# An earlier order for the first third of a hybrid-encoder kernel, and another order for four late weight splits

### Which function is being tuned?

```python
h = rms_norm(x, g_norm) * (1.0 + scale) + shift        # shift, scale, gate: c_silu @ ada_w + ada_b
proj = h @ w_in
qa, ka, va, ga, qb, kb, vb, gb, za, zm = split_columns(proj)
ya = swa_sink_attention(qa, ka, va, sinks) * silu(ga)
log_alpha = log_sigmoid(za @ w_alpha + b_alpha) / 16.0            # za has 16 columns
ob = gla_chunk_causal(qb, kb, vb, log_alpha)           # needs kb and log_alpha of all earlier tokens
yb = rms_norm(ob, g_head) * silu(gb)
merged = sigmoid(zm_a) * (ya @ w_br_a) + sigmoid(zm_b) * (yb @ w_br_b)
out = rms_norm(x + gate * (merged @ w_out), final_g)
```

### Which lines change?

Early part. The loads of row blocks 1 and 2 move ahead of later modulation tiles. `turn(1)` goes to the two banks that `c_silu` has left, so it no longer waits for block 0's copy. The keys of blocks 0 and 1 advance in alternating pieces as their weights come. Block 2's keys run whole before the first shift product, and the shift products are spread between the keys of blocks 3 and 4. When `kz_row` is there, VectorE reads the 16 low-rank columns of blocks 0 and 1 first (`low_rank_read`), and the 256 key columns after them. VectorE tells TensorE of block 0's decayed keys before block 1's are done (`kd_first`). The high and low parts of the key weights, and ScalarE's squares, take other places in their queues.

Late part. Four quarter splits move by a step or so: one to beside branch product 2, one to beside 3, and the fourth quarter of the first output panel from beside the first output product to beside branch product 15. VectorE may split after the first as well as the second product of a merge.

```diff
+    def turn_bank(s, half):
+        return g_acc[half if s == 1 else 2 + half]
...
-            which = {3: (0, 1), 5: (2,), 7: (3,), 11: (0,), 13: (1,), 15: (2,)}.get(n, ())
+            which = {2: (0,), 3: (1,), 5: (2,), 7: (3,), 11: (0,), 13: (1,), 15: (2, 3)}.get(n, ())
         elif n == 0:
-            panel, which = P_BR[1], (3, 4, 5, 6, 7)
+            panel, which = P_BR[1], (4, 5, 6, 7)
...
             rows(0)
+            rows(1)
             ada(ada_scale, 1, scale_loaded, 2)
             ada(ada_scale, 1, scale_loaded, 3)
             ada(ada_scale, 1, scale_loaded, 4)
-            rows(1)
+            rows(2)
             ada(ada_shift, 0, shift_loaded, 0)
-            rows(2)
...
             def za_transpose(p):
-                pe.wait_ge(kz_ready, 2 * p + 2)
                 if p == 0:
                     pe.wait_ge(kzrow_ready, 1)
+                    pe.wait_ge(za_first, 2)
                 else:
+                    pe.wait_ge(kz_ready, 2 * p + 2)
...
             turn(0)
+            turn(1)
             keys(0, range(0, 4))
-            turn(1)
-            keys(0, range(4, KB))
             keys(1, range(0, 4))
+            keys(0, (4, 5))
+            keys(1, (4, 5))
             turn(2)
-            keys(1, range(4, KB))
-            keys(2, range(0, 4))
-            key_shift(range(0, 4))
+            keys(0, (6, 7))
+            keys(1, (6, 7))
+            keys(2)
+            key_shift((0, 1))
             turn(3)
-            keys(2, range(4, KB))
-            keys(3, range(0, 4))
+            key_shift((2, 3))
+            keys(3)
             key_shift((4, 5))
-            keys(3, range(4, KB))
-            key_shift((6, 7))
-            keys(4, range(0, 4))
+            key_shift((6,))
+            keys(4, (0, 1))
+            key_shift((7,))
+            keys(4, (2, 3))
             za_transpose(0)
-            keys(4, range(4, KB))
+            keys(4, (4, 5))
             pe.wait_ge(consts_loaded, 16 * CONSTS)
             pe.wait_ge(masks_ready, 1)
             decay_logits(0)
+            keys(4, (6, 7))
             keys(5, range(0, 6))
             decay_sums(0)
-            keys(5, range(6, KB))
+            keys(5, (6, 7))
...
+            def low_rank_read(s):
+                dve.wait_ge(acc_full, s + 1)
+                V.scalar_tensor_tensor(kz_of(s)[:, 256:KZ], key_bank(s)[:, 256:KZ], rs[:, s:s + 1], kz_row[:, 256:KZ], ALU.mult, ALU.add).then_inc(za_first, 1)
...
             dve.wait_ge(kzrow_ready, 1)
-            for s in range(TURNED):
-                keys_read(s)
+            low_rank_read(0)
+            low_rank_read(1)
+            keys_read(0)
+            keys_read(1)
             low_rank(0)
+            keys_read(2)
+            keys_read(3)
             log_decay(0)
+            weighted_keys(0)
             rms_pair(2)
             keys_read(4)
-            weighted_keys(0)
             low_rank(1)
+            cols_low(6)
             keys_read(5)
-            cols_low(6)
...
                        ).then_inc(frees(names_[0]), 1)
+                splits(names_[0])
...
+            square(4)
             low_rank_high(0)
-            square(4)
             log_terms(0)
+            log_decay_high(0)
             square(5)
-            log_decay_high(0)
             seed_pair(2)
+            weights(0)
             cols_high(6)
-            weights(0)
```

More of the change, by code:

```diff
@@ L275, in build @@
     names = """first_loaded consts_loaded dist_loaded wkz_loaded xo_loaded final_loaded res_loaded stored
-        tanh_c c_two_ready c_full_row c_ready turned plain_ready wkz_scaled scale_summed shift_summed gate_summed gscale_ready shift_ready wkz_hi_ready wkz_ready kzrow_full kzrow_ready
+        tanh_c c_two_ready c_full_row c_ready turned plain_ready wkz_scaled za_first kd_first scale_summed shift_summed gate_summed gscale_ready shift_ready wkz_hi_ready wkz_ready kzrow_full kzrow_ready
         masks_ready gate_full gate_row_ready
@@ L289, in build @@
     (first_loaded, consts_loaded, dist_loaded, wkz_loaded, xo_loaded, final_loaded, res_loaded, stored,
-     tanh_c, c_two_ready, c_full_row, c_ready, turned, plain_ready, wkz_scaled, scale_summed, shift_summed, gate_summed, gscale_ready, shift_ready, wkz_hi_ready, wkz_ready, kzrow_full, kzrow_ready,
+     tanh_c, c_two_ready, c_full_row, c_ready, turned, plain_ready, wkz_scaled, za_first, kd_first, scale_summed, shift_summed, gate_summed, gscale_ready, shift_ready, wkz_hi_ready, wkz_ready, kzrow_full, kzrow_ready,
      masks_ready, gate_full, gate_row_ready,
@@ L587, in turn @@
                 pe.wait_ge(*rows_landed(s))
-                if s:
-                    pe.wait_ge(plain_ready, s)
+                if s == 1:
+                    pe.wait_ge(c_ready, 2)
+                elif s:
+                    pe.wait_ge(plain_ready, s - 1 if s == 2 else s)
                 for k in range(KB):
-                    last = nc.tensor.transpose(g_acc[2 + k // 4][:, (k % 4) * P:(k % 4 + 1) * P], rows_of(s)[:, k * P:(k + 1) * P], ident)
+                    last = nc.tensor.transpose(turn_bank(s, k // 4)[:, (k % 4) * P:(k % 4 + 1) * P], rows_of(s)[:, k * P:(k + 1) * P], ident)
                 last.then_inc(turned, 1)
@@ L649, in outer @@
                 pe.wait_ge(*rows_landed(s))
-                if i == 0:
+                if s == 0:
+                    pe.wait_ge(kd_first, 1)
+                elif i == 0 or p == 0:
                     pe.wait_ge(kd_ready, p + 1)
@@ L653, in outer @@
                     a = slice(hp * P, (hp + 1) * P)
-                    if s == 0:
-                        pe.wait_ge(kz_ready, TURNED + hp)
-                    for half in range(2):
+                    for half in (1, 0) if s == 0 and hp else (0, 1):
+                        if s == 0:
+                            pe.wait_ge(kz_ready, TURNED + (hp and not half))
                         b = slice(half * 512, (half + 1) * 512)
@@ L1090, in _ @@
             scale_of(1)
-            key_weights_low(0)
-            key_weights_low(1)
             scale_of(2)
@@ L1095, in _ @@
             scale_of(4)
+            key_weights_low(0)
+            key_weights_low(1)
             shift_of(0)
@@ L1111, in keys_read @@
                 dve.wait_ge(acc_full, s + 1)
-                V.scalar_tensor_tensor(kz_of(s), key_bank(s)[:, :KZ], rs[:, s:s + 1], kz_row[:], ALU.mult, ALU.add).then_inc(kz_ready, 1)
+                n = 256 if s < 2 else KZ
+                V.scalar_tensor_tensor(kz_of(s)[:, :n], key_bank(s)[:, :n], rs[:, s:s + 1], kz_row[:, :n], ALU.mult, ALU.add).then_inc(kz_ready, 1)
+            def low_rank_read(s):
+                dve.wait_ge(acc_full, s + 1)
+                V.scalar_tensor_tensor(kz_of(s)[:, 256:KZ], key_bank(s)[:, 256:KZ], rs[:, s:s + 1], kz_row[:, 256:KZ], ALU.mult, ALU.add).then_inc(za_first, 1)
             def low_rank(p):
@@ L1138, in weighted_keys @@
                     last = V.scalar_tensor_tensor(kd_of(p)[:, i, :], kz_of(s)[:, 0:256], rs[:, s:s + 1], weight[:, i, :], ALU.mult, ALU.mult)
+                    if s == 0:
+                        last.then_inc(kd_first, 1)
                 last.then_inc(kd_ready, 1)
@@ L1441, in _ @@
             gate_output(1)
+            splits(("zm", 2))
             normalise_output()
-            for n in range(2, 16):
+            for n in range(3, 16):
                 splits(("zm", n))
@@ L1495, in turned_cols @@
                 for half in range(2):
-                    last = A(cols_raw_of(s)[:, half * 512:(half + 1) * 512], g_acc[2 + half][:], ACT.Copy)
+                    last = A(cols_raw_of(s)[:, half * 512:(half + 1) * 512], turn_bank(s, half)[:], ACT.Copy)
                 last.then_inc(plain_ready, 1)
@@ L1599, in _ @@
             turned_cols(0)
+            turned_cols(1)
+            square(1)
             key_weights_high(0)
@@ L1603, in _ @@
             key_weights(3)
-            turned_cols(1)
             key_weights(4)
-            square(1)
+            turned_cols(2)
+            square(2)
             for i in range(2, len(ADA_TILES)):
                 key_weights_high(i)
-            turned_cols(2)
             low_rank_weights()
-            square(2)
             seed_pair(0)
@@ L1796, in _ @@
             for n in range(KB):
+                if n == 0:
+                    splits(("br", 2))
+                if n == KB - 1:
+                    splits(("br", 15))
                 act.wait_ge(m_plain, n + 1)
                 A(m_hi[:, n, :], tmp[:, n % 2, :NT], ACT.Copy).then_inc(m_hi_ready, 1)
-                if n + 1 < KB:
+                if n + 1 < KB - 1:
                     splits(("br", 2 * n + 3))
```

### What did one profiled run look like?

The page is one execution under the profiler, slowest core; times in us unless marked ns, Lnnn a source line. Parts: engine busy times, 40 slices in busy tenths (PEclk is TensorE's granted clock), DMA queues, the critical chain, the costliest instruction groups (busy, mean ns, idle before and its releaser), DMA issues.

```text
span 334.6 us, 5081 instructions; the slowest of 8 cores (332.4 to 334.6 us)
## 1 busy us (share of the span) xinstructions
PE 306.3 (92%) x1942; PEld 254.1 (76%) x1942; DVE 212.4 (63%) x448; ACT 170.7 (51%) x335; POOL 29.2 (9%) x31
## 2 busy tenths in 40 slices
PE   3079898999999999999999999999999999999991
PEld 3048686676667666668998878988999999897891
DVE  1648584664689797964567776837754615756834
ACT  2256718766476664634543856445544534526422
POOL 0000000000000000000000013000000000665132
PEclk9757999999999999999999999999999999999997
DMA  6999989449676799000618240266075365976103
GB/s 172 313 325 320 319 295 300 157 118 315 215 225 228 212 284 322 0 2 0 205 48 253 80 174 0 69 201 237 8 246 163 107 236 140 304 248 189 64 0 125
DMA packets 16843, 60.37 MB, mean 180 GB/s; under 512 B 1922, under 2 KB 2612, under 8 KB 16564
## 3 DMA queue, kind: packets, MB, share of 16 engines
q1 hardware_dynamic: 16260, 58.68, 55.0%
q10 hardware_dynamic: 560, 1.38, 1.4%
HBM read 59.00 MB, written 1.05 MB: 179 GB/s over the span
## 4 chain that ended last, share of the span: by engine, by line
PE 76%; DMA 8%; DVE 6%; SPq 5%; ACT 2%; issue 1%; POOL 1%; POOLq 0%; DVEq 0%
PE bank L540 17%; PE bank L542 17%; PE bank L541 17%; PE bank L659 12%; DMA ada_shift<-in_ada_t 5%; PE bank L569 3%; DMA gate_tiles<-in_ada_t 2%; SPq L424 2%; DVE w_lo L1167 2%; SPq L451 1%; PE bank L767 1%; PE bank L642 1%; SPq L412 1%; PE bank L598 1%; PE bank L794 1%
## 5 line engine op out<-in xcount | busy, mean ns | idle before, releaser
L1167 DVE TENSOR_TENSOR w_lo<-w_raw,w_hi 128x1024 fp32r<-128x1024 f32 x52 | 62.9, 1239 | 31.2 <-ACT w_hi L1532 30.9
L540 PE MATMUL bank<-h_hi,w_hi 128*128 128x256 f32 (+1 forms) x192 | 56.3, 293 | 0.3 <-DVE w_lo L1167 0.3
L1532 ACT ACTIVATE w_hi<-w_raw 128x1024 fp32r<-128x1024 f32 x52 | 53.1, 1053 | 4.6 <-DMA w_raw<-in_w_panels 4.4
L542 PE MATMUL bank<-h_hi,w_lo 128*128 128x256 f32 (+1 forms) x192 | 54.7, 285 | 0.0
L541 PE MATMUL bank<-h_lo,w_hi 128*128 128x256 f32 (+1 forms) x192 | 54.7, 285 | 0.0
L540 PEld LDWEIGHTS bank<-h_hi,w_hi 128*128 128x128 f32 x192 | 36.7, 191 | 1.3 <-issue 0.8
L541 PEld LDWEIGHTS bank<-h_lo,w_hi 128*128 128x128 f32 x192 | 36.7, 191 | 0.3 <-issue 0.2
L542 PEld LDWEIGHTS bank<-h_hi,w_lo 128*128 128x128 f32 x192 | 36.7, 191 | 0.0
L659 PE MATMUL bank<-xr_raw,kd 128*128 128x512 f32 x64 | 28.9, 594 | 0.6 <-issue 0.5
L569 PE MATMUL bank<-wkz_plain,xt_raw 128*128 128x272 f32 x80 | 22.7, 436 | 1.2 <-ACT xt_raw L1496 1.2
L505 POOL TENSOR_TENSOR gt_lo<-gt_plain,gt_hi 128x512 fp32r<-128x512 f32 x4 | 5.7, 1417 | 202.0 <-ACT gt_hi L1691 202.0
(11 more groups left out here) (253 smaller groups left out, 680.6 us busy)
## 6 DMA issues: line engine op xcount, KB each, us to landing
w_raw<-in_w_panels SPq DMA_DIRECT2D x52, 512.0 KB, 6.8
xr_raw<-in_x_rows SPq DMA_DIRECT2D x12, 512.0 KB, 12.4
xt_raw<-in_x_cols SPq DMA_DIRECT2D x9, 512.0 KB, 9.3
gate_tiles<-in_ada_t SPq DMA_DIRECT2D x8, 512.0 KB, 7.8
ada_shift<-in_ada_t SPq DMA_DIRECT2D x3, 1024.0 KB, 18.4
ada_scale<-in_ada_t SPq DMA_DIRECT2D x2, 1024.0 KB, 14.2
xt_raw_more<-in_x_cols SPq DMA_DIRECT2D x3, 512.0 KB, 6.3
h_raw<-in_x_own SPq DMA_DIRECT2D x1, 1280.0 KB, 8.3
```

The lines of the kernel that those rows point to most:

```text
L540: mm(o, a_hi, b_hi, start=start, stop=False)
L542: return mm(o, a_lo, b_hi, start=False, stop=stop)
L1167: V.tensor_tensor(w_lo[:, r], w_raw[:, r], w_hi[:, r].bitcast(F32), ALU.subtract).then_inc(w_ready, 1)
L1532: A(w_hi[:, q % RING], w_raw[:, q % RING], ACT.Copy).then_inc(w_hi_ready, 1)
```

### How fast was the old version?

| what | value |
|---|---|
| median of 3 runs | 336.71 us (336.63 to 337.19) |
| the profiled execution: its own time | 336.37 us |
| its span on the slowest core (core 1) | 334.6 us (332.4 to 334.6 over the cores) |
| TensorE busy with matmuls | 306.3 us, 92% of the span |
| VectorE, ScalarE busy | 212.4 us (63%), 170.7 us (51%) |
| chain that ended last | TensorE 76%, DMA 8%, VectorE 6%, SyncE's issues 5%, ScalarE 2% |

### What was expected?

The prediction took TensorE to bound the kernel from about 57 us on, with modulation's arrival and reduction pacing it until 47 us. Its sum was 336.7 - 2.8 (early part) - 0.5 (late splits) = 333.4 us, range 331.6 to 335.6.

### Did it help?

The edit cost 4.5% of the run time.

| | before | changed |
|---|---|---|
| median | 336.67 us (336.44 to 337.19, 4 runs) | 351.69 us (351.2 to 353.17, 4 runs) |
| ratio | 1 | 1.0446 (95% interval 1.0411 to 1.048) |
| slowest core's span in the profile | 334.6 us | 349.4 us |
| mean granted clock, over the cores | 0.967 to 0.997 | 0.895 to 0.995 |

What follows compares the result with a forecast made beforehand.

Steps and rivals of the forecast that it cites:

- TensorE sets the end from about 57 us on: From the first decay sum to the end: TensorE bounds the kernel, so whatever that sum gains should reach the end.
- moving block 1's transposes early fills idle time for free: Before 20 us: block 1's early transposes fill an idle stretch and no longer stand between half-clock keys.
- The forecast of a slower ending: New TensorE idle gaps at 35 to 47 us bring back the half clock, costing about 5 us: 338.5 us; slower 0.08.
- The early gain of 2.8 us: Ahead of the scan: the first decay sum begins at about 54.2 us instead of 56.8; the scan keeps 2.8 us.
- The late splits, 0.5 us: Moved late splits remove the 0.8 us bank wait and perhaps part of the 0.7 us one; counted as 0.5 us.

### Why was the prediction wrong?

**The main cause.** The new order makes TensorE go from rest through two blocks of transposes straight into key products on real data, mostly at the full rate. In all six executions one to three pairs of cores then had a mean granted clock near 0.9; in the profiled one four cores fell to 0.81 at 25 to 26 us and came back to 1.00 at 185 to 186 us. No row of the profile of before shows 0.81. The slowest core took 349.4 us; the same core took 330.7 us with nothing but block 1's transposes moved back behind block 0's first keys. So the low clock costs some 19 us, and the rest of the change gains about 3.6 us: 332.8 us against 336.4 us before. Put into the kernel before by themselves, the first steps gave 355.7 us against 335.8 us on the same chip, with affected cores in six of six executions against none of seven. That the early part of the order sets off the low clock is shown by this pair. That the place of block 1's transposes decides it is less firm, because that run was on another chip than the one with the first steps by themselves, and the changed kernel's chip isn't on record.

**That TensorE sets the end from about 57 us on: right.** It is why a low clock costs so much. On the slowest core TensorE was busy for 144.94 of 145 us between 40 and 185 us, and nothing could absorb slower matmuls.

**That moving block 1's transposes early fills idle time for free: this is the step that failed.** The reasoning counted durations and idle time, took the full clock behind them as given, and put the cost of the move at nothing; it cost some 19 us. The half-rate keys (8 in 4.00 us) and the rests beside them looked like waste in the profile of before. With them in place 25 of 27 executions had no core with a mean clock under 0.96, and none of four did with the rest of the change added; without them all six had at least one such pair.

**The forecast of a slower ending: the clock was the right subject, the mechanism was another.** It named a fall to the half level because TensorE would idle between 35 and 47 us, at 338.5 us. The rows show 0.81 instead of 0.5, falling at 25 to 26 us under nearly unbroken work. With zeros in the keys of blocks 0 and 1, and TensorE just as busy, the kernel took 332.3 us and no core fell to 0.81. The feared fall exists, but is cheap: in that run two cores read 0.50 for about 3 us after waits of 2.9 and 2.6 us for block 3's rows, and the execution took 331.7 us. The chance of 0.08 was far too low. The forecast also had the half level end at 25 us; core 1 in fact held it until 29.3 us.

**The early gain of 2.8 us: too large.** The first decay sum was forecast for 54.2 us instead of 56.8; on core 1 it began at 56.62 us. The first outer product, which follows it, began 3.1 us earlier than before on core 0 (55.27 instead of 58.36 us), 0.6 us earlier on core 1, the slowest before (58.84 instead of 59.44), and in between on the others. With block 1's transposes back, the last core to reach it did so at 57.94 us instead of 59.55, so 1.6 us earlier. Core 1's ScalarE shows a part of the reason. The square of block 4's rows was put ahead of the low-rank high part, and those rows had not landed:

```profile
48.03 0.40 ACT L1644 ACTIVATE kz_row<-bank 128x272 f32<-128x272 f32 x1 [7.46 <-PE bank L604]
49.90 1.06 ACT L1538 ACTIVATE squares<-xr_raw 128x1024 f32<-128x1024 f32 x1 [1.47 <-DMA xr_raw<-in_x_rows]
50.96 0.36 ACT L1585 ACTIVATE zaT<-bank 16x256 fp32r<-16x256 f32 x1
```

TensorE then waited 1.66 us for the low-rank columns, against 0.79 us on core 0. Block 3's rows were late on core 1 as well, by 1.65 us. The forecast took one moment for all cores, where loads reach the cores at different times.

**The late splits, 0.5 us: too small.** From 60 us on core 1 waited 0.8 us for a bank and 1.0 us for split weights before; what is left of the two is one line of its waits, the second here (total, times, longest):

```profile
PE bank L540 <- DVE w_lo L1167: 1.0, 2, 0.7
PE bank L544 <- DVE tmp L1379: 0.4, 1, 0.4
```

So 1.4 us of these waits went, the wait for split weights altogether. From the first outer product to the end core 1 took 273.2 us instead of 275.2. Added up, the two wrong sizes nearly cancel: 333.4 us was forecast, and 332.8 us is measured with block 1's transposes back, where the clock holds. That these lie so close is luck. Neither late nor early term was tested by itself.

### What carries over to other kernels?

When a change closes gaps in front of a long TensorE-bound stretch on all cores, look at the granted clock of every core, not at one page: a pair of cores at 0.81 for 160 us costs far more than the gaps did. Slow and broken-up first matmuls can be what keeps the clock, so bring one of them back alone before the whole change is thrown away; here the kernel with one step back took 332.8 us instead of 351.7. Compare such kernels on one chip and over several executions, as the low clock also comes without any change now and then (2 of 27 executions of the kernel before). Move work behind a load only after looking at the core that gets that load last.

### What did the runs show of the hardware?

- The granted clock has a level of 0.81 on this kernel, beside 0.5 and 1.0. It depends on how the dense work begins and, as far as shown, on the data: with zeros in two blocks' keys it didn't appear in 4 executions, with real data in 6 of 6, the chip of these six not being on record.
- It comes in pairs of cores. In the profiled execution cores 2 and 3 had it and cores 0 and 1 of the same die didn't; cores 0 and 1 never had it, in any kernel. The Trainium skill's note, in TensorE: Matmul & The Clock Gate, says that the whole die falls; here the measurement decides, and it was pairs.
- It lasted about 160 us on each of the twelve cores that had it in a profiled execution, whenever it began, and ended under load: from 25.8 to 185.8 us on core 3 of the changed kernel, and, where everything was held back, from 33 to 193 us on cores 2 and 3 and from 49 to 209 us on cores 4 and 5. The same note says that it is held while the load lasts; these rows differ, as the clock returned while matmuls ran without a break.
- What stays open: why some pairs fall in one execution and others in the next, why one pair fell only 20 us into the dense work, why cores 0 and 1 don't fall, and whether it counts that all cores reach the full rate within a microsecond or two of each other. No run varied one core against the others.
